# Low parts of the weights and rotary sums: all on VectorE instead of shared between VectorE and GpSimd

### Which function is being tuned?

```python
def rope(x, pos):
    ...
    x1, x2 = xf[..., :half], xf[..., half:]
    out = jnp.concatenate([x1 * cos - x2 * sin, x2 * cos + x1 * sin], axis=-1)
    return out.astype(x.dtype)

def mixer_sublayer(x, positions, g_mix, w_in, b_gate, sink, w_branch_a, w_branch_b, w_out):
    h = rmsnorm(x, g_mix)
    proj = jnp.einsum('bsd,de->bse', h, w_in)      # q/k/v of 3 dilated groups, q/k/v of a window, 2 gates
    ...                                            # rope on q and k, banded attentions
    merged = gates[:, :, 0] * ya + gates[:, :, 1] * yb
    return x + jnp.einsum('bsd,de->bse', merged, w_out)

def mlp_sublayer(x, g_mlp, w_1, w_2):
    h = rmsnorm(x, g_mlp)
    a = jax.nn.relu(jnp.einsum('bsd,df->bsf', h, w_1))
    return x + jnp.einsum('bsf,fd->bsd', a * a, w_2)

def reference(...):
    for l in range(DEPTH):                         # DEPTH = 1, D_MODEL = 1024, D_FF = 4096
        x = mixer_sublayer(...)
        x = cross_sublayer(...)                    # attention to 256 memory tokens
        x = mlp_sublayer(...)
    return rmsnorm(x, g_final)
```

### What does the change do?

VectorE makes the low parts of all 2048 columns of every chunk (two subtractions of 1024 columns), and it also adds the two rotary products, behind a wait for its own products. GpSimd keeps the squares of the features, the copies to own_hi and own_lo and the sums of the two gated branches. The loads and TensorE no longer wait for GpSimd's low parts.

```diff
--- before.py
+++ after.py
@@ -69,7 +69,6 @@
 CW = 2048
 
 FIRST_PARTS = (slice(0, NCOL), slice(NCOL, 2 * NCOL), slice(2 * NCOL, CW))
-LO_DVE = 1536
 W_RING = 3
 RAW_FIRST = 3
 RAW_GATES, RAW_LESS = 9, 19
@@ -221,7 +220,7 @@
         gain_in = [sem("gain_in0"), sem("gain_in1")]
         out_done = sem("out_done")
 
-        w_hi, w_lo_v, w_lo_p, w_used = sem("w_hi"), sem("w_lo_v"), sem("w_lo_p"), sem("w_used")
+        w_hi, w_lo_v, w_used = sem("w_hi"), sem("w_lo_v"), sem("w_used")
 
 
         ones_ready, warm, xf_sq, sq_added, sum_done = sem("ones_ready"), sem("warm"), sem("xf_sq"), sem("sq_added"), sem("sum_done")
@@ -283,7 +282,6 @@
                 if before is not None:
 
                     sy.wait_ge(w_lo_v, 2 * (before + 1))
-                    sy.wait_ge(w_lo_p, before + 1)
                 elif c >= RAW_MORE:
 
                     sy.wait_ge(dpv, PAIRS)
@@ -339,26 +337,6 @@
 
         @block.gpsimd
         def _(pool):
-            def split_lo(c):
-                pool.wait_ge(w_hi, 2 * c + 2)
-                cols = slice(LO_DVE, CW)
-                pool.tensor_tensor(w_lo_t[c % W_RING][:, cols], raw[RAW_SLOT[c]][:, cols],
-                                   w_hi_t[c % W_RING][:, cols].bitcast(F32), ALU.subtract).then_inc(w_lo_p, 1)
-
-            def rope_sum(name):
-                i = ROPE[name]
-
-                pool.wait_ge(rope_mul, i + 1)
-                width = P if name[:3] == "ks_" else NCOL
-                if width == P:
-                    dst = ks_rot[:, int(name[3]), :]
-                else:
-                    turn = [n for n in ROPES if n[:3] != "ks_"].index(name)
-                    dst = rot[turn % 2][:, :]
-                    if turn >= 2:
-                        pool.wait_ge(tr_done, TURN[[n for n in ROPES if n[:3] != "ks_"][turn - 2]] + 1)
-                pool.tensor_tensor(dst, rope_a[:, 0:width], rope_b[:, 0:width], ALU.add).then_inc(rot_done, 1)
-
             pool.memset(ones[:, :], 1.0).then_inc(ones_ready, 1)
             pool.memset(x_sq[2][:, :], 0.0).then_inc(ones_ready, 1)
 
@@ -371,26 +349,14 @@
 
             for k in range(KD):
                 features_square(k)
-                if k in (1, 3):
-                    split_lo(k // 2)
-            split_lo(2)
 
             pool.wait_ge(xf_lo, 2 * KD)
             pool.tensor_copy(own_hi[:, :, :], act_hi[:, :, P::RES].bitcast(F32)).then_inc(own_ready, 1)
             pool.tensor_copy(own_lo[:, :, :], act_lo[:, :, P::RES].bitcast(F32)).then_inc(own_ready, 1)
-            ropes_after = {K1 + 1: [f"k1_{t}" for t in range(NEAR)], KVS: [f"ks_{t}" for t in range(NEAR)],
-                           QS + 1: ["qs"], QD[0] + 1: ["q0"], QD[1] + 1: ["q1"], QD[2] + 1: ["q2"],
-                           K2 + 1: ["k2_0", "k2_1"], K3 + 1: ["k3_0", "k3_1"]}
-            for c in range(1, N_CHUNK - 2):
-                split_lo(c + 2)
-                for name in ropes_after.get(c, ()):
-                    rope_sum(name)
-                if c in (BRANCH + 1, BRANCH + 3):
-
-                    half = (c - BRANCH) // 2
-                    pool.wait_ge(mg_mul, 2 * half + 2)
-                    a, b = (gates[:, D * n + half * NCOL:D * n + half * NCOL + NCOL] for n in range(2))
-                    pool.tensor_tensor(a, a, b, ALU.add).then_inc(mg_done, 1)
+            for half in range(2):
+                pool.wait_ge(mg_mul, 2 * half + 2)
+                a, b = (gates[:, D * n + half * NCOL:D * n + half * NCOL + NCOL] for n in range(2))
+                pool.tensor_tensor(a, a, b, ALU.add).then_inc(mg_done, 1)
 
 
         @block.scalar
@@ -737,12 +703,12 @@
 
             def first_lo_part(b):
                 dve.wait_ge(*((w_hi, 1), (first_hi, 1), (w_hi, 2))[b])
-                cols = slice(FIRST_PARTS[b].start, min(FIRST_PARTS[b].stop, LO_DVE))
+                cols = FIRST_PARTS[b]
                 dve.tensor_tensor(w_lo_t[0][:, cols], raw[0][:, cols], w_hi_t[0][:, cols].bitcast(F32), ALU.subtract)\
                     .then_inc(first_lo if b == 1 else w_lo_v, 1)
 
             def split_lo(c):
-                for b, cols in enumerate((slice(0, CW // 2), slice(CW // 2, LO_DVE))):
+                for b, cols in enumerate((slice(0, CW // 2), slice(CW // 2, CW))):
                     dve.wait_ge(w_hi, 2 * c + b + 1)
                     dve.tensor_tensor(w_lo_t[c % W_RING][:, cols], raw[RAW_SLOT[c]][:, cols],
                                       w_hi_t[c % W_RING][:, cols].bitcast(F32), ALU.subtract).then_inc(w_lo_v, 1)
@@ -870,6 +836,15 @@
                     t = table[:, tile, :].unsqueeze(1).broadcast_to([P, heads, 32])
                     ins = dve.tensor_tensor(pb[:, :, half, :], x[:, :, 1 - half, :], t, ALU.mult)
                 ins.then_inc(rope_mul, 1)
+                dve.wait_ge(rope_mul, i + 1)
+                if heads == 2:
+                    dst = ks_rot[:, int(name[3]), :]
+                else:
+                    turn = [n for n in ROPES if n[:3] != "ks_"].index(name)
+                    dst = rot[turn % 2][:, :]
+                    if turn >= 2:
+                        dve.wait_ge(tr_done, TURN[[n for n in ROPES if n[:3] != "ks_"][turn - 2]] + 1)
+                dve.tensor_tensor(dst, rope_a[:, 0:heads * HD], rope_b[:, 0:heads * HD], ALU.add).then_inc(rot_done, 1)
 
             split_lo(K1 + 2)
             split_lo(K1 + 3)
@@ -1128,7 +1103,6 @@
 
             def chunk_ready(c):
                 pe.wait_ge(w_lo_v, 2 * (c + 1))
-                pe.wait_ge(w_lo_p, c + 1)
 
             def rows(c, k, width=NCOL):
                 cols = slice(k * width, (k + 1) * width)
@@ -1167,7 +1141,7 @@
             for k in range(4):
 
                 pe.wait_ge(xf_lo, 2 * k + 1)
-                pe.wait_ge(*((w_lo_v, 1), (first_lo, 1), (w_lo_v, 2), (w_lo_p, 1))[k])
+                pe.wait_ge(*((w_lo_v, 1), (first_lo, 1), (w_lo_v, 2), (w_lo_v, 2))[k])
                 for t in range(NEAR):
                     hi, lo = near(t)
                     ins = product(bank[t][:, :], hi[:, k, :], lo[:, k, :], *rows(V1, k), k == 0, False)
```

### What did one profiled run look like?

The page is one execution under the profiler, slowest core; times in us unless marked ns, Lnnn a source line. Parts: engine busy times, 40 slices in busy tenths (PEclk is TensorE's granted clock), DMA queues, the critical chain, the costliest instruction groups (busy, mean ns, idle before and its releaser), DMA issues.

```text
span 452.4 us, 6311 instructions; the slowest of 8 cores (448.8 to 452.4 us)
## 1 busy us (share of the span) xinstructions
PE 416.3 (92%) x2413; PEld 346.6 (77%) x2413; DVE 353.9 (78%) x422; ACT 262.8 (58%) x357; POOL 189.2 (42%) x121
## 2 busy tenths in 40 slices
PE   4949999999899899989999999999999899999994
PEld 2837888997677688767799987889977687777783
DVE  2999736539996658695664699994669999999995
ACT  3732421436543567685665656686467766776762
POOL 3775014526673232131222267261334456556441
PEclk9888899999899899999999999999999999999999
DMA  7787722019992444764549988989448999999901
GB/s 197 244 214 247 186 94 93 2 55 284 325 356 96 138 153 175 219 199 155 183 180 280 319 268 284 305 259 351 131 174 254 290 285 323 333 326 343 351 5 46
DMA packets 16157, 98.66 MB, mean 218 GB/s; under 512 B 2304, under 2 KB 2432, under 8 KB 5248
## 3 DMA queue, kind: packets, MB, share of 16 engines
q1 hardware_dynamic: 15840, 97.74, 67.5%
q10 hardware_dynamic: 288, 0.53, 0.5%
HBM read 97.74 MB, written 0.52 MB: 217 GB/s over the span
## 4 chain that ended last, share of the span: by engine, by line
PE 50%; DVE 39%; issue 4%; ACT 3%; DMA 2%; POOL 1%; SPq 0%; DVEq 0%; ACTq 0%; POOLq 0%
DVE w_lo L747 26%; PE bank L1139 12%; PE bank L1140 12%; PE bank L1141 12%; PE bank L1126 4%; DVE x_sq L812 2%; DVE act_lo L805 2%; PE bank L1407 2%; DMA raw<-in_weights 2%; PE bank L1408 2%; PE bank L1409 2%; PE bank L1360 2%; DVE past_lo L805 1%; ACT w_hi L413 1%; DVE hid L1070 1%
## 5 line engine op out<-in xcount | busy, mean ns | idle before, releaser
L747 DVE TENSOR_TENSOR w_lo<-raw,w_hi 128x1024 fp32r<-128x1024 f32 (+1 forms) x168 | 237.8, 1469 | 39.8 <-ACT w_hi L413 39.6
L345 POOL TENSOR_TENSOR w_lo<-raw,w_hi 128x512 fp32r<-128x512 f32 x85 | 142.2, 1677 | 210.0 <-ACT w_hi L413 208.4
L413 ACT ACTIVATE w_hi<-raw 128x1024 fp32r<-128x1024 f32 x168 | 167.5, 1052 | 50.7 <-PE bank L1141 31.6
L1139 PE MATMUL bank<-w_hi,own_hi 128*128 128x512 f32 x208 | 85.8, 412 | 6.8 <-DVE gates L971 2.3
L1140 PE MATMUL bank<-w_lo,own_hi 128*128 128x512 f32 x208 | 82.6, 397 | 0.0
L1141 PE MATMUL bank<-w_hi,own_lo 128*128 128x512 f32 x208 | 82.4, 396 | 0.0
L1139 PE MATMUL bank<-w_hi,act_hi 128*128 128x512 f32 (+1 forms) x120 | 45.5, 379 | 11.0 <-DVE act_lo L805 6.8
L1139 PEld LDWEIGHTS bank<-w_hi,own_hi 128*128 128x128 f32 x208 | 39.7, 191 | 18.3 <-issue 5.3
L1141 PEld LDWEIGHTS bank<-w_hi,own_lo 128*128 128x128 f32 x208 | 39.9, 192 | 8.9
L1140 PEld LDWEIGHTS bank<-w_lo,own_hi 128*128 128x128 f32 x208 | 40.0, 192 | 6.9
L1140 PE MATMUL bank<-w_lo,act_hi 128*128 128x512 f32 (+1 forms) x120 | 44.6, 371 | 0.0
(11 more groups left out here) (194 smaller groups left out, 679.9 us busy)
## 6 DMA issues: line engine op xcount, KB each, us to landing
raw<-in_weights SPq DMA_DIRECT2D x84, 1024.0 KB, 8.2
x_feat<-in_x_turned SPq DMA_DIRECT2D x8, 384.0 KB, 6.5
gates<-in_gate_bias SPq DMA_DIRECT2D x1, 1024.0 KB, 9.2
raw<-in_weights SPq DMA_DIRECT2D x2, 256.0 KB, 8.4
raw<-in_weights SPq DMA_DIRECT2D x1, 512.0 KB, 9.5
gain<-in_g_mem SPq DMA_DIRECT2D x1, 512.0 KB, 13.8
gain<-in_g_cross SPq DMA_DIRECT2D x1, 512.0 KB, 15.0
mem_tile<-in_mem SPq DMA_DIRECT2D x1, 512.0 KB, 10.6
```

Of the source, the lines that this page charges most:

```text
L345: pool.tensor_tensor(w_lo_t[c % W_RING][:, cols], raw[RAW_SLOT[c]][:, cols], w_hi_t[c % W_RING][:, cols].bitcast(F32), ALU.subtract).then_ ...
L413: act.activation(w_hi_t[c % W_RING][:, cols], raw[RAW_SLOT[c]][:, cols], ACT.Copy).then_inc(w_hi, 1)
L747: dve.tensor_tensor(w_lo_t[c % W_RING][:, cols], raw[RAW_SLOT[c]][:, cols], w_hi_t[c % W_RING][:, cols].bitcast(F32), ALU.subtract).then_i ...
L1139: pe.matmul(dst, hi, whi, start=first, stop=False)
```

### How long did it take before?

| the page of before | |
|---|---|
| busy, share of the span | PE 416.3 us (92%), DVE 353.9 us (78%), ACT 262.8 us (58%), POOL 189.2 us (42%) |
| mean granted TensorE clock | 0.969 to 0.987 of full speed on the eight cores |
| chain that ended last | PE 50%, DVE 39%, of which DVE's low parts (L747) 26%, POOL 1% |
| low parts on DVE (L747) | x168, 237.8 us busy, mean 1469 ns |
| low parts on POOL (L345) | x85, 142.2 us busy, mean 1677 ns |
| high parts on ACT (L413) | 50.7 us idle before them, 31.6 us of it until PE (L1141) |
| rotary sums on POOL (L360), 512 columns | x13, 20.4 us busy, mean 1568 ns |
| rotary products on DVE (L868) | 17.4 us idle before them, 8.8 us of it until POOL's sum (L360) |
| PE's waits, 110 to 160 us | 2.2 us for POOL's low parts, 0.5 us for POOL's rotary sums |
| HBM | 97.74 MB read, 217 GB/s over the span, 326 to 351 GB/s in the MLP's slices |

### Did it help?

Faster: a run takes 5.4% less time than it did.

The changed kernel took 430.8 us (median), the kernel before 455.6 us in the runs beside it: a ratio of 0.946, 95% interval 0.944 to 0.947. It is 24.8 us faster; forecast were 441 us and a range of 432 to 449 us. The profiled execution took 431.2 us; its slowest core has a span of 429.4 us. Some executions of these kernels fall into a slower state, in which some of the cores show a lower granted clock, and are some per cent longer; all ratios are taken between executions outside it.

A forecast was written before the change was run, and what follows sets the result against it. VectorE was taken to bound the MLP, with TensorE taking over after the change. MLP 7 us, 335 to 362 us 2 us, projections 3 us and start 2 us summed to 14 us: 441 us, range 432 to 449.

The forecast's parts named there:

- TensorE's own chain: What remains outside the MLP, 335 to 362 us, projections and start: bound by TensorE itself, so the change gives nothing there.
- VectorE bounds the MLP, TensorE takes over at 11.5 us a period: MLP: VectorE fills periods of 12.6 us; after the change it needs at most 11.0 us, below TensorE's 11.5 us.
- Seven periods give 7 us: MLP: with TensorE taking over, seven periods give back about 1 us each, 7 us.
- A chunk costs VectorE 2.43 us afterwards: MLP: without GpSimd beside it, VectorE's two subtractions of a chunk take 2 x 1216 ns, 2.43 us.
- 335 to 362 us gives 2 us: Stretch from 335 to 362 us: chained the same way as the MLP, gives 2 us.
- The projections give 3 us: Projections: VectorE idles 8.8 us for GpSimd's rotary sums, TensorE a few us for its results; less waiting gives 3 us.
- The start gives perhaps 2 us: Start: VectorE's work on features and squares also runs beside GpSimd; the squares stay there, so perhaps 2 us.
- Weights at 329 GB/s may be a ceiling and hold the MLP at 12.6 us: Strongest opposing case: weight transfers hold MLP periods at 12.6 us, MLP gives nothing, kernel ends at 456 us (within 2%: 0.21).

### Why the prediction had the direction and the cause right and the size wrong

What failed is the size of two terms. The prediction gave the projections 3 us, counted from the waits that name GpSimd, and gave the stages behind them (attention, gates, cross attention, 165 to 326 us) nothing, as "TensorE's own chain". They gave 6.8 and 4.4 us, because VectorE's slowed instructions lay on the chain there too. From there to the end it was nearly right as a sum (9 us forecast, 9.4 us measured).

The main cause: as long as GpSimd subtracted 512 columns of every weight chunk, each of its 85 subtractions held up VectorE by about 1 us, and VectorE was what the kernel waited for ahead of the MLP and in the MLP, and for much of the projections. Core 0 of the kernel before, then of the changed kernel (busy us, mean ns of one):

```profile
L747 DVE TENSOR_TENSOR w_lo<-raw,w_hi 128x1024 fp32r<-128x1024 f32 x84 | 131.4, 1564 | 37.9 <-ACT w_hi L413 37.6
L747 DVE TENSOR_TENSOR w_lo<-raw,w_hi 128x512 fp32r<-128x512 f32 x84 | 115.4, 1374 | 0.0
...
L713 DVE TENSOR_TENSOR w_lo<-raw,w_hi 128x1024 fp32r<-128x1024 f32 x168 | 200.8, 1245 | 46.6 <-ACT w_hi L379 46.5
```

Before, the low parts on VectorE took 131.4 + 115.4 = 246.8 us for 84 subtractions of 1024 columns and 84 of 512; at the durations that the traces show for them alone, 1216 ns and 677 ns, they would have taken 159 us. The surplus of 88 us over 85 GpSimd subtractions is 1.03 us each. With GpSimd gone, twice 1024 columns took 168 x 1245 ns = 209.2 us by the same sum of durations (200.8 us busy, as one starts a little before the last ends), less than the 1536 columns did beside it. The low parts moved alone, with the rotary sums left on GpSimd, gave almost the whole gain (431.4 us); the sums moved alone gave little (451.7 us). The change put back in one respect, a GpSimd subtraction on scratch data that nobody waits for, made the changed kernel 34 us slower (465.2 us, 2.2% slower than the kernel before); a memset in its place cost nothing (430.2 us), and three memsets a chunk that loads and TensorE did wait for cost nothing either (430.3 us). So the slowing of VectorE by GpSimd's subtractions is shown as the cause, and the hand-offs of the low parts to GpSimd are shown not to be one. That it is the reading of operands that slows VectorE is argued: a memset also computes nothing, and no run tried a GpSimd instruction that reads one operand.

How it looks in the trace: the kernel before, core 0, VectorE's line from 366 to 367.2 us and GpSimd's from 364 to 369.5 us (instructions: duration ns min/median/max, first and last start).

```profile
L747 DVE TENSOR_TENSOR w_lo<-raw,w_hi x2: 677/1496/2315, 365.6 to 366.2; 128x512 fp32r<-128x512 f32 x1, 128x1024 fp32r<-128x1024 f32 x1
...
L345 POOL TENSOR_TENSOR w_lo<-raw,w_hi x2: 1452/1508/1565, 363.1 to 366.0; 128x512 fp32r<-128x512 f32 x2
```

VectorE's 1024 columns start at 366.2 us, just behind GpSimd's 1452 ns from 366.0 us, and take 2315 ns: the 1216 ns that they need, plus 1.1 us, about what was left of GpSimd's instruction. The 512 columns at 365.6 us, which begin ahead of it, take 677 ns. The other way round it is GpSimd that is held up: at 370.33 us VectorE's 1024 columns start and take 1209 ns, GpSimd's 512 columns start at 370.38 us and take 2294 ns, where its shortest takes 1281 ns; then VectorE's 512 columns start at 371.5 us and take 1772 ns, 1.1 us over their 677 ns.

```profile
L345 POOL TENSOR_TENSOR w_lo<-raw,w_hi x1: 2294/2294/2294, 370.4 to 370.4; 128x512 fp32r<-128x512 f32 x1
```

So the later instruction seems to wait for the earlier one rather than to share with it; that is read from the durations, no run tried it apart. The Trainium skill, SBUF — State Buffer, section "SBUF: two separate sides", says so: VectorE with two SBUF inputs and a GpSimd instruction that reads SBUF contend for a shared pair of ports, which whichever starts first holds for the whole instruction while the other waits; a GpSimd instruction that only writes is not in the way. The trace agrees (2315 ns against 1216 ns), and so does the memset, which reads nothing and cost nothing.

Point by point:

- "VectorE bounds the MLP, TensorE takes over at 11.5 us a period" (a period is four chunks): right. A period fell from 12.6 to 11.55 us, and TensorE was busy for 70.9 of the 71 us from 340 us on (core 0).
- "Seven periods give 7 us": the stretch from the first relu to the last went from 79.2 to 73.7 us, 5.5 us. Of the seven gaps between the eight relus on core 0 only five gave 1.0 to 1.2 us; the first, of 2.5 us, grew by 0.3 us and the second gave 0.4 us.
- "A chunk costs VectorE 2.43 us afterwards": right, 2 x 1220 ns = 2.44 us in the MLP.
- "335 to 362 us gives 2 us": the stretch from 326 us to the first relu, at 351 us, gave 3.1 us, and the tail after the last relu 0.8 us. The prediction cut these stages elsewhere; from about 330 us to the end it has 2 + 7 = 9 us, and 3.1 + 5.5 + 0.8 = 9.4 us were measured.
- "The projections give 3 us": the first term that failed; they gave 6.8 us. It was built from the waits that name GpSimd (8.8 us of VectorE's idle time for its sums, of which only 2.9 us fall into this stage on core 0, and 2.2 us and 0.5 us of TensorE's waits) and left out that the slow low parts lay on the chain there too, as in the MLP. The chain of the kernel before from 95 to 165 us puts 30.6% on VectorE's low parts and 9.0% on GpSimd's. On core 0 VectorE's low parts went from 42.0 us busy (95 to 165 us) to 30.6 us (93 to 157 us), for 5.5 us of added sums. Moving the sums alone gave 3.3 us in this stage, the low parts alone 5.4 us, both 6.8 us. In the changed kernel the largest item of this stage's chain is a transfer of weights (22.6%, one piece of 14.5 us).
- "The rest is TensorE's own chain and gives nothing": wrong, the second term that failed; 4.4 us between 165 and 326 us. TensorE was idle for 4.7 of these 161 us, and in the changed kernel for 1.0 of 157 us (core 0). It did wait there for VectorE's short work: 2.3 us for the gates, and 1.5 us for xn, the residual times the norm's gain. The gates' own instruction took 739 ns, no longer than after; so it came late, and the chain of this stage shows what VectorE did ahead: low-part subtractions of 512 columns with 1.76 us at 196 and at 208 us, where they need 677 ns. Of xn 512 columns took up to 1690 ns. After, the wait for the gates is 0.8 us, the one for xn is gone, and xn takes 692 ns. These two are 3.0 of the 4.4 us; the rest is not traced to one wait. With the useless GpSimd subtraction added, this stage took 165.2 us instead of 156.8 us; with the memset, 156.8 us.
- "The start gives perhaps 2 us": 3.3 us in the mean over the cores. It differs by core by about as much (the first own multiply came between 92.1 and 95.1 us), but it is there in all seven kernels measured: the first own multiply came at 96.1 to 96.5 us in the three in which GpSimd subtracts beside every chunk, and at 92.2 to 93.7 us in the four in which it does not.
- "Weights at 329 GB/s may be a ceiling and hold the MLP at 12.6 us": the strongest way to the other side did not come. The weights came at 340 to 344 GB/s in the MLP of after (core 0, 360 to 383 us), with the queues 100% busy. It is close, though: four chunks are 4.19 MB (12.7 us at 329 GB/s), so a period of 11.55 us uses up 363 GB/s, more than came. The difference must have come from chunks that were loaded ahead; by that estimate the loads would in the end hold a longer MLP at about 12.3 us a period. And on the slowest core ScalarE waited 3.0 us in the MLP for transfers, where the same core's ScalarE waited for none in the kernel before.

The lines behind the two terms that failed, core 0: the chain from 95 to 165 us of the kernel before, the chain from 93 to 157 us of the changed kernel, and TensorE's waits for the gates (196 to 264 us) and for xn (264 to 326 us) in the kernel before (us in total, times, longest us).

```profile
by line: DVE w_lo L747 30.6%; issue 23.6%; POOL w_lo L345 9.0%; ACT w_hi L413 6.8%; DVE rope_b L871 5.8%; POOL rot L360 5.6%; DVE rope_a L868 4.6%; ACT sp L512 2.3%; DVE neg_s L900 2.0%; DVE sp L896 1.9%; PE bank L1140 1.8%; PE bank L1141 1
...
by line: DMA raw<-in_weights 22.6%; PE bank L1113 15.5%; PE bank L1115 14.8%; PE bank L1114 14.8%; DVE w_lo L713 10.7%; PE bank L1101 5.9%; PE bank L1245 4.0%; PE bank L1258 3.5%; ACT w_hi L379 3.3%; DVE rope_b L837 1.5%; DVE rope_a L834 1.
...
PE bank L1139 <- DVE gates L971: 2.3, 3, 1.7
...
PE bank L1126 <- DVE xn L1007: 1.5, 1, 1.5
```

The sum: forecast 2 + 3 + 0 + 2 + 7 = 14 us, measured 3.3 + 6.8 + 4.4 + 3.1 + 5.5 + 0.8 = 23.9 us in the mean over the cores, 24.8 us in the median time. The cause that was counted in the MLP, at 1 us a period, acted at every chunk of the kernel, and was left out wherever a wait did not carry GpSimd's name. The direction and the MLP's period were no luck; each came by the way that was forecast.

### What carries over to other kernels?

An engine's help is worth its columns minus what it costs the helped one. Before sharing elementwise work between VectorE and GpSimd, compare the duration of the same VectorE instruction with and without a GpSimd instruction beside it (in the MLP here 2059 against 1220 ns), and multiply the difference by the number of GpSimd instructions. Here GpSimd's quarter of the columns saved VectorE 0.54 us a chunk (1216 less 677 ns) and cost it 1.03 us. When such a cost is found, look for it in every stage in which the slowed engine is on the chain, small work between the big pieces included, and not only where the waits name the helper.

### What did the runs show of the hardware that was not expected?

- A GpSimd subtraction of 128x512 that reads only its own scratch slows VectorE's 128x1024 subtraction from 1245 to 1561 ns in the mean over the kernel (core 0); memsets of the same size don't, even at 134.5 us of GpSimd's time in all (1231 ns). What counts is what GpSimd does, not that it is busy.
- It goes both ways: GpSimd's own subtraction of 128x512 takes 1281 ns at its shortest and 2294 ns when it starts just behind VectorE's (core 0 of the kernel before).
